# The shared expert's down products behind those of the first routed expert, in a two-layer trunk with 64 experts

**Trace summary.** How to read it: one execution, slowest core, us unless ns; L and a number is a source line. 1 busy time by engine, 2 the same in 40 slices (tenths; PEclk the granted TensorE clock), 3 DMA queues, 4 the chain that set the end, 5 groups by cost and what they waited for, 6 DMA issues and landing times.

```text
span 1600.3 us, 28409 instructions
## 1 busy us (share of the span) xinstructions
PE 1500.8 (94%) x10878; PEld 956.4 (60%) x10878; DVE 567.3 (35%) x1705; ACT 436.6 (27%) x975; POOL 160.6 (10%) x212
## 2 busy tenths in 40 slices
PE   5999999999999999899999989989999999999997
PEld 2678676655555555556577767756555555555564
DVE  4224555622222222222237972466222222222223
ACT  1211121233222222222232153312332222222233
POOL 0001301001010101010010061010110101010000
PEclk9999999999999999999999999999999999999999
DMA  9796779999999999999595656749999999999991
GB/s 367 314 359 212 257 291 382 401 402 417 416 417 416 417 416 416 416 417 407 195 334 111 176 174 225 292 174 390 409 416 416 417 417 416 417 417 417 416 404 56
DMA packets 132328, 553.21 MB, mean 346 GB/s; under 512 B 19535, under 2 KB 36893, under 8 KB 93862
## 3 DMA queue, kind: packets, MB, share of 16 engines
q1 hardware_dynamic: 113778, 514.28, 81.2%
q0 software_dynamic: 15472, 35.02, 6.1%
q10 hardware_dynamic: 3012, 3.00, 0.6%
HBM read 563.19 MB, written 8.96 MB: 358 GB/s over the span
## 4 chain that ended last, share of the span: by engine, by line
PE 64%; DMA 28%; DVE 4%; ACT 2%; issue 1%; SPq 1%; ACTq 1%; DVEq 0%
DMA ring<-in_moe_w_down 28%; PE PS L1534 16%; PE PS L1569 9%; PE PS L784 6%; PE PS L1481 5%; PE PS L944 4%; PE PS L1473 3%; PE PS L471 2%; PE PS L2109 2%; PE PS L2105 2%; PE PS L1361 1%; SPq L1245 1%; PE PS L1488 1%; PE PS L2161 1%; PE PS L1406 1%
## 5 line engine op out<-in xcount | busy, mean ns | idle before, releaser
L1534 PE MATMUL PS<-ring,arena 128*64 128x256 f32 x4224 | 482.8, 380 | 43.2 <-DMA ring<-in_moe_w_down 32.0
L1534 PEld LDWEIGHTS PS<-ring,arena 128*64 128x64 f32 x4224 | 337.5, 137 | 229.6 <-issue 134.6
L1569 PE MATMUL PS<-ring,arena 128*64 128x512 f32 x1056 | 256.6, 606 | 2.6 <-ACT arena L1873 1.9
L1774 DVE TENSOR_TENSOR arena<-arena,PS 128x128 f32<-128x128 f32 x134 | 38.5, 288 | 502.3 <-ACT arena L1856 502.3
L1868 ACT COPY arena<-PS 64x512 f32<-64x512 f32 x134 | 77.5, 578 | 290.4 <-PE PS L1569 290.4
L1481 PE MATMUL PS<-y_parts,oh_pair 128*128 128x512 f32 x520 | 154.0, 418 | 0.0
L1760 DVE TENSOR_SCALAR y_parts<-arena 128x512 fp32r<-128x512 f32 x130 | 62.8, 483 | 250.1 <-ACT arena L1869 250.1
L1569 PEld LDWEIGHTS PS<-ring,arena 128*64 128x64 f32 x1056 | 65.1, 136 | 130.6 <-issue 79.9
L1856 ACT ACTIVATE arena<-PS 128x128 f32<-128x128 f32 x134 | 37.2, 278 | 359.1 <-PE PS L1534 354.4
L1889 POOL COPY arena<-arena 128x1 int32 (+1 forms) x71 | 24.8, 349 | 928.8 <-PE PS L1473 876.6
L1481 PEld LDWEIGHTS PS<-y_parts,oh_pair 128*128 128x128 f32 x520 | 87.8, 189 | 33.0 <-issue 21.5
(11 more groups left out here) (550 smaller groups left out, 1400.4 us busy)
## 6 DMA issues: line engine op xcount, KB each, us to landing
ring<-in_moe_w_gate SPq DMA_DIRECT2D x132, 1024.0 KB, 14.2
ring<-in_moe_w_up SPq DMA_DIRECT2D x132, 1024.0 KB, 17.3
ring<-in_moe_w_down SPq DMA_DIRECT2D x132, 1024.0 KB, 22.6
ring<-in_w_ada SPq DMA_DIRECT2D x36, 1024.0 KB, 12.1
ring<-in_gla_w_in SPq DMA_DIRECT2D x8, 1152.0 KB, 16.7
ring<-in_w_ada SPq DMA_DIRECT2D x8, 1152.0 KB, 9.6
ring<-in_dsa_w_in SPq DMA_DIRECT2D x6, 1024.0 KB, 20.0
arena<-in_state_gla POOLq DMA_DIRECT2D x8, 512.0 KB, 8.3
```

What stands on the lines that cost most here:

```text
L1534: m = pe.matmul(PS[64 * half:64 * half + 64, 5, 0:256].rearrange("p (g n) -> p g n", g=2), rows[:, k, CAP * b:CAP * b + CAP], gu[:, :, k, ...
L1569: m = pe.matmul(PS[64 * j:64 * j + 64, 7, :], hTt[b][:, kk * CAP:(kk + 1) * CAP], wd[kk][:, 512 * j:512 * j + 512], start=(kk == 0), stop= ...
```

**Old kernel.**

- median of three runs: 1601.68 us
- profiled execution, its own time: 1602.5 us
- span of the profile: 1600.3 us
- PE (TensorE matmul) busy: 1500.8 us, 94%
- VectorE, ScalarE, GpSimd busy: 567.3, 436.6, 160.6 us
- moved by DMA: 553.21 MB, 346 GB/s on average
- layer 0's experts, chain of waits: begin at 271.16 us
- layer 1's experts, chain of waits: begin at 1067.05 us

**Task.**

```python
def swiglu(x, w_g, w_u, w_d):
    return (jax.nn.silu(x @ w_g) * (x @ w_u)) @ w_d

def moe_ffn(h, w_router, router_bias, w_gate, w_up, w_down, ws_gate, ws_up, ws_down):
    ...
    s = jax.nn.sigmoid((x @ w_router).astype(jnp.float32))
    sel = s + router_bias.astype(jnp.float32)
    grp_score = lax.top_k(sel.reshape(N, N_GROUPS, -1), 2)[0].sum(-1)
    _, gidx = lax.top_k(grp_score, TOPK_GROUPS)
    ...
    _, eidx = lax.top_k(jnp.where(emask, sel, -jnp.inf), TOP_K)
    wsel = jnp.take_along_axis(s, eidx, axis=-1)
    wsel = wsel / jnp.sum(wsel, axis=-1, keepdims=True) * ROUTE_SCALE
    y = routed_experts(x, eidx, wsel.astype(x.dtype), w_gate, w_up, w_down) + swiglu(x, ws_gate, ws_up, ws_down)
    return y.reshape(shp)

def reference(...):
    ...
    for i in range(DEPTH):
        ...
        xp = xp + gt1p[:, None, :] * mp
        xs = xs + gt1s[:, None, :] * ms
        ...
        xp = xp + gt2p[:, None, :] * moe_ffn(modulate(xp, norm_ffn[i], sh2p, sc2p), *mo)
        xs = xs + gt2s[:, None, :] * moe_ffn(modulate(xs, norm_ffn[i], sh2s, sc2s), *mo)
```

**Modification.** The products of the shared down weights are taken out of the route stage into a function of their own, called behind the down products of expert 0, ahead of expert 1. The one other product of that place in the route stage, with the identity (L1410), stays. The shared down weights get another place in the arena, under the tiles of output rows (`ysb`) and the rows of tokens that are stored (`hrow`); so ScalarE's first write of output rows waits for `sh_acc`, and the transfer of the weights waits for the store of the rows and is issued later in the queue. The two transfers of expert 60's down weights, of 512 KB each, which wait for `sh_acc`, move behind the transfers of expert 4. The wait for `OV` ahead of the experts stays.

```diff
--- before.py
+++ after.py
@@ -1173,10 +1173,11 @@
         tk.at[0] = KT * TOK
         sgS, hsS = tk(2, TOK), tk(2, TOK)
         sh_w = [arena[:, tk.at[0]:tk.at[0] + THIRD], shT.rearrange("p k t -> p (k t)")[:, 0:THIRD],
-                arena[:, tk.at[0] + THIRD:tk.at[0] + 2 * THIRD]]
+                arena[:, tk.at[0] + 2 * THIRD:tk.at[0] + 3 * THIRD]]
         xg = [tk(D) for _ in range(2)]
         xgT = [tk(KT, P) for _ in range(2)]
         hrow = arena[:, tk.at[0]:tk.at[0] + TT * D].rearrange("p (t n) -> p t n", t=TT)
+        assert tk.at[0] == KT * TOK + 2 * 2 * TOK + 2 * THIRD
         ysb = [tk(D) for _ in range(2)]
         sg = [tk(P) for _ in range(2)]
         hm = [tk(P) for _ in range(2)]
@@ -1218,7 +1219,7 @@
         hrow_d = [nc.dram_tensor(f"h_rows{l}", (TOK, D), F32, kind="Internal").ap() for l in range(2)]
 
 
-        PER = dict(route_w=32, logits=1, hrow_T=3, hrow_sb=3, route_exp=1, sh_gu=1, mask=1, place=1,
+        PER = dict(moe_in=48, logits=1, hrow_T=3, hrow_sb=3, route_exp=1, sh_gu=1, mask=1, place=1,
                    sh_h=1, nch=1, base=1, places=1, QR_T=1, OV=1,
                    over_T=1, sh_silu=1, hrow_out=48, acc=1, lists=7, sel=7, sel_used=7, sh_acc=1)
 
@@ -1249,8 +1250,8 @@
                 sp.wait_ge(S("mix_in"), 2)
             else:
                 sp.wait_ge(S("mod_fold"), 3)
-            sp.dma_start(wr, ins["moe_w_router"][l].rearrange("(k p) e -> p k e", p=P)).then_inc(S("route_w"), 16)
-            sp.dma_start(rb, ins["moe_router_bias"][l:l + 1, :].broadcast_to([P, NE])).then_inc(S("route_w"), 16)
+            sp.dma_start(wr, ins["moe_w_router"][l].rearrange("(k p) e -> p k e", p=P)).then_inc(S("moe_in"), 16)
+            sp.dma_start(rb, ins["moe_router_bias"][l:l + 1, :].broadcast_to([P, NE])).then_inc(S("moe_in"), 16)
 
         def sp_shared(l, thirds=range(3)):
 
@@ -1263,10 +1264,12 @@
                     sp.wait_ge(S("kv_out"), 96)
             if 1 in thirds:
                 sp.wait_ge(S("mix_out"), KT * (l + 1))
+            if 2 in thirds:
+                sp.wait_ge(S("hrow_out"), PER["hrow_out"] * l + 48)
             for t in thirds:
                 src = ins[("shared_w_gate", "shared_w_up", "shared_w_down")[t]][l]
                 k = 2 if t == 2 else KT
-                sp.dma_start(sh_w[t].rearrange("p (k n) -> p k n", k=k), src.rearrange("(k p) n -> p k n", p=P)).then_inc(M(l, "extra_loaded1"), 16)
+                sp.dma_start(sh_w[t].rearrange("p (k n) -> p k n", k=k), src.rearrange("(k p) n -> p k n", p=P)).then_inc(M(l, "extra_loaded1") if t < 2 else S("moe_in"), 16)
 
         def sp_expert_first(l, u):
             s, n = it_ex[l][u]
@@ -1292,6 +1295,8 @@
             for i in range(1, 3):
                 for u in range(WS):
                     load(i, u)
+                    if i == 1 and u == 0:
+                        sp_spare_down(l)
             if l:
                 sp.wait_ge(S("lists"), PER["lists"] * l + 7)
                 sp_final_weight()
@@ -1333,7 +1338,7 @@
             else:
                 item_ready(pe, it_ada[1][0])
                 pe_ada_sum(1, 0, NEXT_SUM, between=lambda: pe_norm_spread(1))
-            pe.wait_ge(S("route_w"), PER["route_w"] * l + 32)
+            pe.wait_ge(S("moe_in"), PER["moe_in"] * l + 32)
             for k in range(KT):
                 pe_chunk(2 * l + 1, k)
                 m = pe.matmul(PS[0:NE, 7, 192:192 + TOK], wr[:, k, :], hT[:, k, 0:TOK], start=(k == 0), stop=(k == KT - 1))
@@ -1354,8 +1359,6 @@
             m.then_inc(S("route_pe"), 1)
             turn_h(1)
             turn_h(2)
-            wd2 = sh_w[2].rearrange("p (k n) -> p k n", k=2)
-
             def shared_in(t, j, ks=range(KT)):
                 for k in ks:
                     m = pe.matmul(PS[:, 4 + 2 * t + j, 0:TOK], sh_w[t].rearrange("p (k n) -> p k n", k=KT)[:, k, j * P:(j + 1) * P], hT[:, k, 0:TOK], start=(k == 0), stop=(k == KT - 1))
@@ -1364,7 +1367,7 @@
                 item_ready(pe, it_ada[1][1])
                 pe_ada_sum(1, 1, NEXT_SUM)
             pe.wait_ge(S("hrow_sb"), PER["hrow_sb"] * l + 3)
-            pe.wait_ge(M(l, "extra_loaded1"), 48)
+            pe.wait_ge(M(l, "extra_loaded1"), 32)
             shared_in(0, 0)
             shared_in(0, 1).then_inc(S("route_pe"), 1)
 
@@ -1400,20 +1403,26 @@
             pe.wait_ge(S("lists"), PER["lists"] * l + 1)
             if l == 0:
                 pe_ada_turn(4, 4)
+            if l == 0:
+                pe.wait_ge(S("mod_T"), 5)
+            pe.matmul(PS[:, 4, 256:466].rearrange("p (a n) -> p a n", a=2), K["ident"], hT[:, 0:2, TOK:TOK + 105], start=True, stop=True, skip_group_check=True)
+            route_dve(pe, l, "OV")
+
+        def pe_shared_out(l):
+
+            wd2 = sh_w[2].rearrange("p (k n) -> p k n", k=2)
+            pe.wait_ge(S("moe_in"), PER["moe_in"] * (l + 1))
             for kk in range(2):
                 for T in range(2):
                     for j in range(2):
                         pe.matmul(PS[:, 2 * T + j, :], hsS[:, kk, T * P:(T + 1) * P], wd2[:, kk, 512 * j:512 * j + 512],
                                   start=(kk == 0), stop=(kk == 1), skip_group_check=True)
-            if l == 0:
-                pe.wait_ge(S("mod_T"), 5)
-            pe.matmul(PS[:, 4, 256:466].rearrange("p (a n) -> p a n", a=2), K["ident"], hT[:, 0:2, TOK:TOK + 105], start=True, stop=True, skip_group_check=True)
+            pe.wait_ge(S("lists"), PER["lists"] * l + 2)
             for kk in range(2):
                 for j in range(4):
                     m = pe.matmul(PS[32 * j:32 * j + DEC, 4, 0:256], hsS[:, kk, SEQ:TOK], wd2[:, kk, 256 * j:256 * j + 256],
                                   start=(kk == 0), stop=(kk == 1), skip_group_check=True)
             m.then_inc(S("sh_acc"), 1)
-            route_dve(pe, l, "OV")
 
         def pe_over(l):
 
@@ -1569,6 +1578,8 @@
                     m = pe.matmul(PS[64 * j:64 * j + 64, 7, :], hTt[b][:, kk * CAP:(kk + 1) * CAP],
                                   wd[kk][:, 512 * j:512 * j + 512], start=(kk == 0), stop=(kk == 1), skip_group_check=True)
             m.then_inc(M(l, "y"), 1)
+            if isinstance(n, int) and n == 0:
+                pe_shared_out(l)
 
         apart = 2
 
@@ -1595,7 +1606,7 @@
             def body(i, n, h2, u, over):
                 s, first = it_ex[l][u]
                 if over:
-                    pe_body(l, i, n, h2, u, over_slot(l, u), M(l, f"extra_loaded{u}"), i * 48 + (96 if u else 112), over)
+                    pe_body(l, i, n, h2, u, over_slot(l, u), M(l, f"extra_loaded{u}"), i * 48 + (80 if u else 112), over)
                 elif isinstance(n, int) and n == SPARE:
                     pe_body(l, i, n, h2, u, None, M(l, "extra_loaded0"), 64, over)
                 elif isinstance(n, int) and n > SPARE:
@@ -1864,6 +1875,8 @@
                 if b == 0 and (not isinstance(h2, int) or h2 >= 2):
                     act.wait_ge(M(l, "split"), h2 * 2 if over else h2 * 2 - 2)
                 act.wait_ge(M(l, "y"), n + 1)
+                if isinstance(n, int) and n == 0:
+                    act.wait_ge(S("sh_acc"), l + 1)
                 q = slice(CAP * b, CAP * b + CAP)
                 act.copy(ysb[par][q, 0:512], PS[0:CAP, 7, :])
                 act.copy(ysb[par][q, 512:D], PS[CAP:P, 7, :]).then_inc(M(l, "ysb"), 1)
@@ -2780,16 +2793,16 @@
             sp_router(0)
             sp_expert_first(0, 0)
             sp_ada(1, range(1))
-            sp_shared(0, (0, 2))
+            sp_shared(0, (0,))
             sp_ada(1, range(1, 3))
             sp_shared(0, (1,))
             sp_ada(1, range(3, 4))
             sp_expert_first(0, 1)
             sp_spare_in(0, 0)
+            sp_shared(0, (2,))
             sp_expert_first(0, 2)
             sp_spare_in(0, 1)
             sp_expert_first(0, 3)
-            sp_spare_down(0)
             sp_experts(0)
             sp_dsa()
             sp_ada(1, [5, 6, 7])
@@ -2797,14 +2810,14 @@
             sp_dout(1)
             sp_expert_first(1, 0)
             sp_router(1)
-            sp_shared(1, (0, 2))
+            sp_shared(1, (0,))
             sp_expert_first(1, 1)
             sp_shared(1, (1,))
             sp_expert_first(1, 2)
             sp_spare_in(1, 0)
             sp_expert_first(1, 3)
+            sp_shared(1, (2,))
             sp_spare_in(1, 1)
-            sp_spare_down(1)
             sp_experts(1)
             sp_final()
```

**After the run.** Run time went up by 0.76%.

The kernel after takes 1612.40 us, the median of eight runs (1610.02 to 1617.72), beside 1601.53 us for eight runs of the kernel before (1598.28 to 1603.50). The ratio is 1.0076, with a 95% interval of 1.0059 to 1.0092: 10.9 us slower by the medians. The profiled execution after took 1610.17 us, with a span of 1608.2 us. All these executions were in the fast state.

The account below looks back on a forecast made before the run. It took TensorE as the bound until about 430 us, then transfers. Delays of 4.0 us (layer 1) and 2.1 (layer 0) gave +6.1, less 0.8 for hidden waits: 1607.0 us forecast, range 1602.8 to 1609.8.

Parts of the forecast that it names:

- expert 0 can't start earlier by the length of the moved work: Ahead of expert 0, VectorE's copy (layer 1) and last modulation entry (layer 0) limit the turning's lead to 3.8 and 5.7 us.
- the moved work: Shared down products, moved between experts 0 and 1: 8.3 us less about 0.5 for the staying identity product, so 7.8.
- expert 0 ends earlier by as much as it starts: At expert 0's end, the turning's whole lead was to remain: 3.8 us in layer 1, 5.7 in layer 0.
- The sum: Delay of expert 1 and all behind it, 4.0 us in layer 1 and 2.1 in layer 0: +6.1 us.
- 0.8 us taken off for waits that the later start hides: Behind the moved products, small waits were to be hidden by the later start, cutting the loss by 0.8 us.
- the lead in the transfers ends after one load, and the delay passes to the end: At the ring, expert 4's transfer starts early, the next needs expert 1's slot; TensorE's delay reaches the layer's end.
- The forecast's rival: First slot released 3.8 and 5.7 us earlier keeps transfers ahead all loop: 1592 us; chance of over 0.2% faster 0.11.

**Why the prediction was wrong.**

The direction and most of the mechanism were right, the size was not: 1607.0 us was forecast, a loss of 5.4, with a range up to 1609.8, and the kernel took 1612.4, a loss of 10.9.

**The main cause** is that TensorE got 8.2 us of work between experts 0 and 1 of each layer and got back only 3.1 us (layer 0) and 1.6 us (layer 1) of its time ahead of them. Part of the time that the products left free became a wait (2.00 us in layer 0; 4.03 us in layer 1, on VectorE), and behind that wait TensorE's clock was down to half, which slowed expert 0. With the lead that remained at the end of expert 0 (3.1 us in layer 0, 1.6 in layer 1), expert 1 ended 5.2 and 6.6 us later than before, 11.7 in sum. With the empty waits filled by spare products and nothing else changed, expert 0 ran at full clock in both layers and expert 1 came only 2.4 and 4.5 us later, 6.9 in sum. The difference, 4.8 us, is the clock's; the rest is the order's. Of the clock's part 3.4 us were left at the end in the traces and 3.7 by the medians, since the filled kernel lost 1.2 us again further on.

**Right: expert 0 can't start earlier by the length of the moved work.** The prediction had it that VectorE's last copy in layer 1 and the last modulation entry in layer 0 hold the turning of the first rows, and that this turning comes 3.8 us (layer 1) and 5.7 us (layer 0) earlier. Measured: 3.74 and 5.68. TensorE waited 4.03 us for that copy and 2.00 us for that entry.

**Wrong, the step that failed: expert 0 ends earlier by as much as it starts.** The sum carried the lead of 3.8 us (layer 1) and 5.7 us (layer 0) to the end of expert 0, as if its 32 gate and up products cost the same 3.67 us. They took 5.00 and 5.99. By the windows some 2.7 and 4.7 us of that went at a granted clock of 0.50, 1.2 GHz, which at half the speed makes the 1.3 and 2.3 us more. The turning ahead of them was slower as well. Of the lead 1.64 and 3.06 us were left: 2.1 and 2.6 us lost. With the waits filled, the products took 3.67 us in both layers and the lead was 3.74 and 5.79 us. This lifts 6.1 us of forecast loss to 10.8. That it then all but equals the measured 10.9 is in part luck, since the smaller errors below nearly cancel. The moved products had not only used TensorE's waiting time, they had also kept its clock up: the kernel before held 1.00 throughout this place, and so did the kernel with spare products in the waits.

The Trainium skill, "TensorE: Matmul & The Clock Gate", Part 1, says that the throttled clock is the default state and activity releases it, and that the length of the slow start differs from run to run. The traces agree: 0.50 behind the idle time, and in layer 1 the same 32 products took 5.00 us in the changed kernel and 6.34 with the shared products halved, with the same waits ahead of them. The same part warns of long idle gaps and, as a second failure, of frequent short ones. The trace shows the second kind too: in the kernel whose wait of 4 us alone was filled, layer 1's clock still fell, with no wait over 0.8 us in the 8 us ahead of it.

**Mis-sized by a little: the moved work.** 7.8 us per layer was taken from the rows. Expert 1 ended 14.97 us behind expert 0 instead of 6.76, 8.2 us more, or 0.8 us more than forecast over both layers.

**Wrong: 0.8 us taken off for waits that the later start hides.** None was hidden. From the end of expert 1 to that of expert 2 both kernels took 8.05 us in both layers.

**Right: the lead in the transfers ends after one load, and the delay passes to the end.** The weights of four experts fit into the ring, and expert n+4's load waits for the end of expert n. The forecast's rival had the early release of the first slot keep the ring ahead. Counted from the layer's first router product, expert 4's load was issued at 49.5 us in layer 0, where it had been at 52.5, but expert 5's waited for expert 1, until 64.5 us instead of 59.3. With the prompt part of the shared products done twice, expert 1 came 7.0 us later in layer 0 and 8.4 in layer 1, and the two stages were longer by 7.4 and 8.6 us than the changed kernel's. In the changed kernel itself the delay of 5.15 us at expert 3 of layer 0 was 4.95 at expert 63, and 5.01 in layer 1 was 5.05. The transfer-bound stretch gave next to nothing back.

**What gave a part back.** In the profile before, layer 1's expert 3 had itself run into the low clock. The page's digits for the clock don't show it, since a 9 is anything from 90% up, and so it isn't right that the clock was at its full level throughout, as it was read there. The windows of the kernel before show it (length, then busy times, then granted clock, DMA share, GB/s), though TensorE was never idle there; it had just done products of 34 columns.

```profile
1095.00:1096.00 1.00, 1.00 (x12) 0.92 (x12) 0.08 (x1) 0.00 (x0) 0.00 (x0) 1.00 1.00 410
1096.00:1097.00 1.00, 1.00 (x5) 0.62 (x4) 0.97 (x6) 0.00 (x0) 0.00 (x0) 0.86 1.01 426
1097.00:1098.00 1.00, 1.00 (x10) 0.12 (x8) 0.90 (x4) 0.27 (x1) 0.00 (x0) 0.50 1.01 426
```

From the end of expert 2 to that of expert 3 this execution took 10.97 us in layer 1, and the changed kernel 9.41 in both layers. So of 6.6 us at the end of expert 1 only 5.0 remained at the end of expert 3 in layer 1. From the first router product on, the stages were 5.8 us (layer 0 and the mixer of layer 1) and 5.1 us (layer 1) longer, 10.9 in all, as the medians say.

**What stays open.** Whether expert 3 meets the low clock differed between kernels (9.41 or about 10.95 us), and the traces don't tell what decides it. This is in good part why the kernel with half of the shared products gained 2.8 us where 7.8 were expected: it had 7.7 us less work, and lost 1.3 us in layer 1's expert 0 and 1.5 us in each layer's expert 3 to the clock. The kernel with all waits filled took 1610.1 us, 7.2 over the kernel before measured beside it (ratio 1.0035, interval 1.0021 to 1.0050). By the ratios the filling is worth 6.6 us, by the medians 3.7, and the runs alone would not show its size. They don't show either that layer 1's filling of the short waits helped: with the long waits alone filled the kernel took 1610.0 us (7.5 over the kernel before), though expert 0's products still took 5.30 us there. In the filled kernel layer 1 lost 1.2 us between experts 17 and 20, where the transfers became the bound two experts sooner than in the changed kernel; why is not known. With the products in their old place and the transfers in their new order the kernel took 1606.0 us, ratio 1.0014; in part that was the clock in other places, and in layer 1 2.3 us came between experts 15 and 20 from waits for down weights. How much of that hangs on the new order of the transfers was not settled. In the changed kernel both moved transfers fell into slack.

**What to carry to other kernels.**

Before work is moved out of a stage, look at what the engine will meet there next: if a wait on another engine stays, the time isn't given back, and the work is paid in full at the new place. On TensorE such a hole can have a second price, the clock of what follows; so look at the granted clock, and add a term for the next group of products (here 1.3 to 2.8 us on 3.7). And where a ring is refilled as its first users finish, ask whether a delay of these users reaches the end. Here it did, though transfers bound the middle.

**What the runs showed of the hardware.**

A wait of 2.0 us in layer 0 was followed by a granted clock of 0.50 and 2.3 us of extra time for 32 products. In layer 1, with 3.6 us of filling behind a sparse stretch, the clock fell with three waits of 0.62 to 0.77 us; short products in the last two of them and a fuller filling of the first kept it at 1.00. The clock of a TensorE that is busy all the time can fall too: behind products of 34 columns in the kernel before it went to 0.50 for some 3 us, at a busy share of 1.00 (as the profile models the ends of matmuls). Behind the same products it stayed at 1.00 in both layers of the changed kernel.

A delay put in at experts 0 and 1 was still there 62 experts later (5.15 us and 4.95 in layer 0 of the changed kernel), through a stretch in which TensorE waited for down weights, and in two other kernels it had grown there by 1.2 and 2.0 us.
